# Expert units of 32 rows on four column groups, turned on VectorE, with gate and up in one matmul

**Trace summary.** How to read it: one execution, slowest core, us unless ns; L and a number is a source line. 1 busy time by engine, 2 the same in 40 slices (tenths; PEclk the granted TensorE clock), 3 DMA queues, 4 the chain that set the end, 5 groups by cost and what they waited for, 6 DMA issues and landing times.

```text
span 1166.4 us, 21822 instructions
## 1 busy us (share of the span) xinstructions
PE 1064.1 (91%) x8635; PEld 713.1 (61%) x8635; DVE 375.9 (32%) x885; ACT 244.3 (21%) x490; POOL 216.3 (19%) x306
## 2 busy tenths in 40 slices
PE   5999999999989989899999998946999999999992
PEld 4445764456745757677677754425776767777671
DVE  3100838967858656100000004344111111111110
ACT  4111232116755345200000002121101101011010
POOL 1000110201000000030000010011444444444442
PEclk9999999998989999999999999976999999999996
DMA  9642655336000256960200046076896997999964
GB/s 350 224 154 103 213 160 198 118 115 205 1 1 1 74 194 241 301 168 1 108 37 0 1 163 253 19 267 247 285 334 222 363 372 254 343 375 381 372 228 135
DMA packets 103858, 221.06 MB, mean 190 GB/s; under 512 B 9901, under 2 KB 18141, under 8 KB 103442
## 3 DMA queue, kind: packets, MB, share of 16 engines
q1 hardware_dynamic: 90048, 181.73, 43.3%
q0 software_dynamic: 13712, 38.19, 11.2%
q10 hardware_dynamic: 18, 0.04, 0.0%
HBM read 203.43 MB, written 19.13 MB: 191 GB/s over the span
## 4 chain that ended last, share of the span: by engine, by line
PE 80%; DVE 8%; ACT 4%; issue 3%; DMA 3%; POOL 0%; SPq 0%; DVEq 0%; ACTq 0%; POOLq 0%
PE ps L2153 18%; PE ps L2044 12%; PE ps L1697 10%; PE ps L2164 9%; PE ps L2055 6%; PE ps L2099 4%; PE ps L1725 3%; PE ps L1744 3%; PE ps L1658 2%; PE ps L1640 2%; DMA mem<-in_w_ada 2%; DMA mem<-in_x_sample 1%; PE ps L2158 1%; PE ps L1826 1%; ACT mem L988 1%
## 5 line engine op out<-in xcount | busy, mean ns | idle before, releaser
L2153 PEld LDWEIGHTS ps<-mem 128*64 128x64 f32 x3584 | 199.5, 138 | 25.0 <-issue 21.7
L2153 PE MATMUL ps<-mem 128*64 128x128 f32 x3584 | 210.5, 276 | 2.3 <-DVE mem L1602 0.9
L2044 PE MATMUL ps<-mem 128*128 128x320 f32 x512 | 139.2, 432 | 1.1 <-DVEq L1400 1.1
L2044 PEld LDWEIGHTS ps<-mem 128*128 128x128 f32 x512 | 97.2, 190 | 41.7 <-issue 1.3
L1697 PE MATMUL ps<-mem 128*128 128x512 f32 (+1 forms) x320 | 113.3, 514 | 1.8 <-ACT mem L948 0.9
L2164 PE MATMUL ps<-mem 128*64 128x512 f32 x448 | 107.1, 596 | 4.2 <-DVE mem L1616 1.2
L1697 PEld LDWEIGHTS ps<-mem 128*128 128x128 f32 x320 | 54.1, 190 | 58.6 <-issue 58.6
L761 POOL TENSOR_TENSOR mem<-mem 128x320 f32<-128x320 f32 x16 | 13.7, 858 | 389.8 <-DVEq L1441 389.8
L1640 PE MATMUL ps<-mem 128*128 128x128 f32 x432 | 64.9, 288 | 17.6 <-DVE mem L1469 7.5
L1438 DVE TENSOR_TENSOR mem<-mem,ps 128x320 f32<-128x320 f32 x32 | 15.6, 487 | 192.8 <-PE ps L2055 192.8
L1614 DVE TENSOR_TENSOR mem<-mem,ps 128x128 f32<-128x128 f32 x56 | 16.1, 288 | 189.3 <-PE ps L2153 189.3
(11 more groups left out here) (301 smaller groups left out, 1243.2 us busy)
## 6 DMA issues: line engine op xcount, KB each, us to landing
mem<-in_w_exp_gate SPq DMA_DIRECT2D x16, 2048.0 KB, 14.6
mem<-in_w_exp_up SPq DMA_DIRECT2D x16, 2048.0 KB, 17.7
mem<-in_w_exp_down SPq DMA_DIRECT2D x16, 2048.0 KB, 23.8
mem<-in_w_ada SPq DMA_DIRECT2D x12, 2048.0 KB, 14.6
mem<-in_w_in SPq DMA_DIRECT2D x9, 2048.0 KB, 14.0
mem<-in_cache_b_k SPq DMA_DIRECT2D x8, 1024.0 KB, 5.7
mem<-in_cache_b_v SPq DMA_DIRECT2D x8, 1024.0 KB, 8.8
mem<-in_w_out SPq DMA_DIRECT2D x2, 2048.0 KB, 12.0
```

The source lines that it names most:

```text
L2044: last = mm(b[:, 0:320], w[:, k, P * (m % 4):P * (m % 4) + P], hT[:, k, 320 * h:320 * h + 320], start=(k == 0), stop=(k == KD - 1))
L2153: last = mm(b[UNIT * h:UNIT * h + UNIT, 0:P], x_, w[:, k, 256 * h + P * c:256 * h + P * c + P], start=(k == 0), stop=(k == KD - 1), skip_g ...
```

**Timings so far.**

| what | value |
|---|---|
| time, median of 3 runs | 1163.79 us (1163.09 to 1164.67) |
| span of the profiled execution | 1166.4 us |
| TensorE busy | 1064.1 us, 91% of the span |
| VectorE, ScalarE, GpSimd busy | 375.9, 244.3, 216.3 us |
| DMA moved | 221.06 MB, mean 190 GB/s |
| units (scatters into the result) | 28 |

**Task.**

```python
for e in range(N_EXPERTS):                       # 16, d_model 1024, d_expert 512
    hidden = jax.nn.silu(hf @ w_gate[e]) * (hf @ w_up[e])
    y = y + gates[:, e:e + 1] * (hidden @ w_down[e])
...
x = x + g2 * grouped_moe(h, ...)                 # g2: one row for the prompt, one for each request
```

**Modification.** Units have 32 rows, gathered as four quarter rows on 128 partitions. VectorE turns them in 32x32 blocks, so the columns of the normalised rows, the router weights and the down weights are stored in a matching block order. TensorE computes gate and up of a unit in one set of 32 matmuls of 256 columns on four column groups, and the down product of the unit before in 16 of 256 columns. An expert has at least two units, and experts run group by group in turn. The g2 rows are no longer gathered: prompt rows are scaled with one resident g2 row, and sample rows are collected without g2 and finished at the end. Down weights load in four transfers of 32 partitions. Buffers of gather and scatter are doubled, and gate and up slots reload together.

```diff
-UNIT = 64
-UNITS = NE + 2 * TOK // UNIT
-HALF = D // 2
+UNIT = 32
+UNITS = 68
+MOST = TOK // UNIT + 1
+QRT = D // 4
...
-        hx = view(O_TMP, HALF)
-        hxT = view(O_TMP + 512, HALF, "p (c r) -> p c r", r=P)
-        sil = [view(O_TMP + 1024 + 128 * i, 128) for i in range(2)]
-        hid = [view(O_TMP + 1280 + 128 * i, 128) for i in range(2)]
-        hidT = [view(O_TMP + 1536 + 128 * i, 128) for i in range(2)]
-        yj = view(33792, HALF)
+        def gate_and_up(i):
+            apart = mw_at[3 * i + 1] - mw_at[3 * i]
+            return view(mw_at[3 * i], 2 * apart, "p (w n) -> p w n", w=2)
+
+        mw_gu = [gate_and_up(i) for i in range(3)]
+        mw_down = [mw[3 * i + 2].rearrange("p (k n) -> p k n", k=4) for i in range(3)]
+        hx = [view(O_TMP + QRT * i, QRT) for i in range(2)]
+        hxT = view(O_TMP + 512, QRT)
+        sil, hid, hidT = (view(O_TMP + 768 + 128 * i, 128) for i in range(3))
+        gate_row = [view(O_TMP + 2048 + QRT * i, QRT) for i in range(2)]
+        yj = [view(O_TMP + 2560 + QRT * i, QRT) for i in range(2)]
+        ysm = view(O_TMP + 3072, 1024)
+        g2_sample = view(O_F + SLAB, 1024)
...
+            def expert_of(n):
+                return EPG * (n % NG) + n // NG
+
+            def expert_part(n, w):
+
+                k, e = 3 * (n % 3) + w, expert_of(n)
+                if w == 2:
+                    src = a["w_exp_down"][0, e].rearrange("(q b j) n -> q j b n", q=4, j=UNIT)
+                    for q in range(4):
+                        sp.dma_start(mw_down[n % 3][UNIT * q:UNIT * q + UNIT], src[q]).then_inc(w_ld[k], 16)
+                else:
+                    src = a[("w_exp_gate", "w_exp_up")[w]][0, e].rearrange("(k p) n -> p k n", p=P)
+                    sp.dma_start(mw[k].rearrange("p (k n) -> p k n", k=KD), src).then_inc(w_ld[k], 16)
+
+            def hold(sm, val):
+                sp.wait_ge(sm, val)
+                sp.sem_inc(held["sp"], 1)
 
             sp.wait_ge(merge_read, 1)
             for w in range(3):
                 expert_part(0, w)
+            expert_part(1, 2)
+            sp.wait_ge(wo_done, 1)
             expert_part(1, 0)
-            sp.wait_ge(wo_done, 1)
             expert_part(1, 1)
-            expert_part(1, 2)
             expert_part(2, 0)
             sp.wait_ge(e_in, 1)
             expert_part(2, 1)
             sp.wait_ge(slots_ready, 1)
             sp.wait_ge(h2_st[0], 48)
             sp.wait_ge(h2_st[1], 32)
-            sp.wait_ge(hx_ld, 16)
+            sp.wait_ge(hx_ld[0], 16)
             sp.wait_ge(unit_w_ready, 1)
             expert_part(2, 2)
-            for e in range(3, NE):
-                for w, part_used in enumerate((gate_used, up_used, down_used)):
-                    sp.wait_ge(part_used, e - 2)
-                    expert_part(e, w)
+            for n in range(3, NE):
+                end = nc.sync.value_load(unit_0[0:1, n - 2:n - 1], min_val=2, max_val=UNITS)
+                hold(gu_full, end)
+                expert_part(n, 0)
+                expert_part(n, 1)
+                hold(down_full, end)
+                expert_part(n, 2)
...
+            def gather(u, p, column):
+
+                g.tensor_copy(idx_in[p], ids[:, column, 0:1].rearrange("p j a -> p (j a)")).then_inc(idx_in_ready, 1)
+                hold(idx_in_ready, u + 1)
+                pool.indirect_dma_start(hx[p], None, h2_quarters,
+                                        bass.IndirectOffsetOnAxis(ap=idx_in[p], axis=0)).then_inc(hx_ld[p], 16)
+
+            def scatter(u, p, column):
+
+                hold(y_ready, u + 2)
+                g.tensor_copy(idx_out[p], ids[:, column, 1:2].rearrange("p j a -> p (j a)")).then_inc(idx_out_ready, 1)
+                hold(idx_out_ready, u + 1)
+                pool.indirect_dma_start(y_quarters, bass.IndirectOffsetOnAxis(ap=idx_out[p], axis=0), yj[p], None,
+                                        compute_op=ALU.add).then_inc(y_st[p], 16)
...
+            with pool.Fori(1, pairs) as i:
+                for p in range(2):
+                    u = i * 2 + p
+                    hold(hxT_ready, u + 1)
+                    gather(u + 2, p, bass.ds(u + 2, 1))
+                    scatter(u - 2, p, bass.ds(u - 2, 1))
...
+            def unit(u, p, column):
+
+                hold(gu_full, u + 1)
+                s.activation(sil, bank(1, 128), ACT.Silu).then_inc(sil_done, 1)
+                if column.__class__ is not slice:
+                    hold(y_ready, u)
+                s.activation(gate_row[p], g2_quarters, ACT.Identity, scale=slot_a[:, column],
+                             bias=slot_b[:, column]).then_inc(gate_row_ready, 1)
...
+            act.wait_ge(y_all, 1)
+            for n in range(2):
+                act.dma_start(ysm[:, 512 * n:512 * n + 512], yd[SEQ:TOK, 512 * n:512 * n + 512]).then_inc(ysm_ld[n], 16)
...
+            def turn_x(v_, p, u):
+
+                hold(hx_ld[p], v_ * 16 + 16)
+                hold(gu_full, u)
+                v.transpose(hxT, hx[p]).then_inc(hxT_ready, 1)
+
+            def take_y(v_, p, u, settled=True):
+
+                hold(down_full, u + 1)
+                hold(gate_row_ready, u + 1)
+                if settled:
+                    hold(y_st[p], v_ * 16)
+                v.tensor_tensor(yj[p], bank(2, QRT), gate_row[p], ALU.mult).then_inc(y_ready, 1)
+
+            def product(u):
+
+                hold(sil_done, u + 1)
+                if u.__class__ is not int or u:
+                    hold(hidT_ready, u)
+                v.tensor_tensor(hid, sil, bank(1)[:, 128:256], ALU.mult).then_inc(hid_done, 1)
+
+            def turn_hid(u):
+
+                hold(hid_done, u + 1)
+                v.transpose(hidT, hid).then_inc(hidT_ready, 1)
...
+            with dve.Fori(2, pairs) as i:
+                turn_x(i, 1, i * 2 + 1)
+                product(i * 2)
+                take_y(i - 1, 1, i * 2 - 1)
+                turn_hid(i * 2)
+                turn_x(i + 1, 0, i * 2 + 2)
+                product(i * 2 + 1)
+                take_y(i, 0, i * 2)
+                turn_hid(i * 2 + 1)
...
-            def turn_x():
-                turn4(bank(0), [hx[:, P * c:P * c + P] for c in range(4)]).then_inc(x_full, 1)
-
-            def project(w, b, c, done):
-
+            def gate_up(n, u):
+
+                w, z = mw_gu[n % 3], bank(1, 2 * P).rearrange("p (w n) -> p w n", w=2)
                 for k in range(KD):
-                    x_ = hxT[:, k % 4, UNIT * (k // 4):UNIT * (k // 4) + UNIT]
-                    for h in range(2):
-                        last = mm(b[UNIT * h:UNIT * h + UNIT, 0:P], x_, w[:, k, 256 * h + P * c:256 * h + P * c + P],
-                                  start=(k == 0), stop=(k == KD - 1), skip_group_check=True)
-                last.then_inc(done, 1)
-
-            def turn_h(c):
-                tr(bank(5)[:, P * c:P * c + P], hid[c], ident).then_inc(hT_full[c], 1)
-
-            def down(w, c):
-
-                for h in range(2):
-                    for n in range(2):
-                        last = mm(bank(7)[UNIT * n:UNIT * n + UNIT, :], hidT[c][:, UNIT * h:UNIT * h + UNIT],
-                                  w[:, 2 * h + c, 512 * n:512 * n + 512], start=(c == 0 and h == 0), stop=(c == 1 and h == 1),
+                    for q in range(4):
+                        last = mm(z[UNIT * q:UNIT * q + UNIT], hxT[:, UNIT * k:UNIT * k + UNIT],
+                                  w[:, :, 512 * k + P * q:512 * k + P * q + P], start=(k == 0), stop=(k == KD - 1),
                                   skip_group_check=True)
-                return last
-
-            pe.wait_ge(hx_ld, 16)
-            turn_x()
-            for e in range(NE):
-                n = nc.tensor.value_load(unit_n[0:1, e:e + 1], min_val=1, max_val=TOK // UNIT)
-                at = nc.tensor.value_load(unit_0[0:1, e:e + 1], min_val=0, max_val=UNITS - 1)
-                part = [mw[3 * (e % 3) + w].rearrange("p (k n) -> p k n", k=4 if w == 2 else KD) for w in range(3)]
+                last.then_inc(gu_full, 1)
+
+            def down(n, u):
+
+                hold(hidT_ready, u + 1)
+                hold(y_ready, u + 1)
+                for k in range(4):
+                    for q in range(4):
+                        last = mm(bank(2, QRT)[UNIT * q:UNIT * q + UNIT], hidT[:, UNIT * k:UNIT * k + UNIT],
+                                  mw_down[n % 3][:, k, QRT * q:QRT * q + QRT], start=(k == 0), stop=(k == 3),
+                                  skip_group_check=True)
+                last.then_inc(down_full, 1)
+
+            for n in range(NE):
+                units = nc.tensor.value_load(unit_n[0:1, n:n + 1], min_val=2, max_val=MOST)
+                at = nc.tensor.value_load(unit_0[0:1, n:n + 1], min_val=0, max_val=UNITS - 2)
                 for w in range(2):
-                    pe.wait_ge(w_ld[3 * (e % 3) + w], 16 * (e // 3 + 1))
-                with pe.Fori(0, n) as i:
```

(177 more changed lines are left out.)

128 lines of the change are left out of this document (52 added, 76 removed).

**Forecast.** The prediction took weight loads to end last: DMA from about 815 us for some 265 to 275 us, weights ending near 1085, plus 10 and 22 us, a span near 1117 and a time of 1114 us, range 1080 to 1160.

**Outcome.** The edit cost 3.5% of the run time.

The changed kernel takes 1206.84 us (1202.39 to 1211.59), the kernel before 1163.44 us in the same comparison: a ratio of 1.035, 95% interval 1.033 to 1.038. The change costs 43 us. The profiled execution has a span of 1199.8 us.

A forecast was written before the change was run, and what follows sets the result against it.

The forecast's parts named there:

- the price of the weights: Expert stage, weight loads: 83.89 MB take 225 us, or 372 GB/s, as in the kernel before.
- The sum: DMA in the expert stage: weights 225 us plus gathers and scatters 60 us, some 265 to 275 us at share 1.04.
- the last expert: After the weights end near 1085 us, the last expert adds 10 us.
- the end of the program: After the last expert, the last scatter and copy-out keep their 22 us.
- the forecast span of 1117: Whole program: span near 1117 us, 49 us less than before, giving a time of about 1114 us.
- The named risk: Down weights in four transfers of 32 partitions at half rate: 5.6 us more per expert, about 1187 us; slower 0.11.
- The units are 48: Expert stage: units of 32 rows make about 48 or 49, where 64 rows needed 28.
- an estimate of 60: Expert stage, gathers and scatters: without gate-row gathers, about 13 MB in half-sized packets, 60 us.
- Gather and scatter cost GpSimd what they had cost: GpSimd per unit: gather 0.98 us, scatter 1.62 us, 4.6 us with index copies and gaps, 225 us in all.
- the forecast's path: Loads start about 815 us, weights end near 1085, last expert adds 10 us, last scatter and copy-out 22 us.
- a TensorE term: TensorE in the expert stage: 48 matmuls of 58 ns, 2.8 us per unit, 140 us for all units.

**Why the prediction was wrong.**

The prediction was 1114 us, between 1080 and 1160, with faster at 0.86; the time is 1206.84 us, 43 us slower than before.

**The main cause** is the way the down weights are loaded: four transfers that each write 32 neighbouring partitions. They run at about half the rate of the others. With these transfers changed to 32 partitions at every fourth place, and the columns of the gate and up matmuls reordered to match, the kernel took 1115.40 us; with the same reordered columns and 32 neighbours it took 1205.69 us. The two have the same bytes, issues and matmuls; each transfer reads other rows of the source, but that is not it: a version that reads the source in the changed kernel's own order and writes all 128 partitions (its rows land in another order, so its outputs differ) took 1111.99 us. Put alone into the kernel before, transfers of 32 neighbours raised 1166.29 us to 1242.67 (ratio 1.061).

**The step that failed: the price of the weights.** The sum took 225 us for 84 MB from rows where every weight transfer writes all 128 partitions, and carried it to transfers of 32. In the changed kernel the same bytes took 293 us of queue time. In the profiled execution TensorE's last wait for weights ended at 1156.8 us, where the forecast had the weights end near 1085; the last expert then took 22 us in place of 10 and the end of the program 21 in place of 22, which makes up the 83 us between the forecast span of 1117 and the measured 1199.8. From 840 to 1060 us the changed kernel loaded 55.41 MB, and the version whose down weights come in one transfer onto all 128 partitions 73.14 MB; at 6.29 MB an expert, that is 25.0 against 18.9 us, and 6.1 us times 13 experts make 79 of the 91 us by which the two differ. The rest was not taken apart.

**The named risk was the right one, at the wrong weight.** The prediction's strongest way to slower was this very transfer at half rate, 5.6 us more an expert and 1187 us. The measured rate is half (194 against 383 GB/s, worked out from queue times), and the time 20 us beyond that figure. No row of the kernel before shows a weight load to a part of the partitions, so this was an open price on the limiting resource, and 0.11 for slower was too small a chance for it. The range ended at 1160, below the time of a case that the text itself had priced.

**TensorE was mis-sized too, at a smaller cost.** The prediction had 48 matmuls of 58 ns a unit, 2.8 us. The price was right (57 ns at full granted clock in the version without later weight loads), the count was not: each of these float32 matmuls of the code stands twice in the records, 96 a unit, about 5.5 us. The trace of before shows it: 3,584 gate and up matmuls recorded for 28 units is 128 a unit, and the code has 64. Without the later weight loads the kernel still takes 1093.71 us, so TensorE is close to the weights where these run at full rate. In the changed kernel most of this hides behind the wait for weights; it shows in the units after the last weights (22 us in place of 10, the first 6 of them at a granted clock of 0.50).

**What held.** The units are 48. The gathers and scatters took 64 us of queue time against an estimate of 60. Gather and scatter cost GpSimd what they had cost. In the changed kernel the weights end last, as forecast.

**What was luck.** With the down weights in one transfer at full rate the kernel took 1115.48 us, 1.5 us from the forecast, but not by the forecast's path. There the loads ran out at about 1065 us, 20 us before the forecast's 1085. TensorE, which waited for no weights after 1007 us, went on until 1093, about 28 us behind the last weights where the forecast had 10. The two errors cancel: weights that ended sooner, and a TensorE term of half its true size.

**What it was not.** Not the four issues: four transfers onto 128 partitions took 1113.95 us. Not smaller packets, nor the later issue of the down part: both are in the version at 1115.48 us. The granted clock of 0.86 from 840 to 1060 us, where the kernel before had 1.00, goes with TensorE's waits for weights (59.5 us in that stretch): it is at its lower level, 0.50 (1.2 GHz), from 930 to 933 us, after TensorE ran out of weights, and at 1.00 (2.4 GHz) from 942 to 951, where TensorE is busy throughout. In the kernel without later loads it is 1.00 throughout (820 to 1060 us). The DMA engines stay at a share of 1.03 meanwhile, so the clock isn't what holds the loads back.

**What to carry to other kernels.**

Where loads set the end, price a transfer by its shape on both sides, not by its bytes: which partitions it writes and what its source counts first. A DMA share of 1.0 says that the engines are occupied, not that they are moving bytes at their rate, so read GB/s beside it. When a layout on chip asks for an awkward transfer, look for a permutation that another step takes for free: here the matmul reads its weight columns in pieces of 32 at no cost in time that shows (379 ns each at full granted clock with pieces and without), and the weights stay in natural order, which made a loss of 3.5% a gain of 4.4%.

**What the runs showed of the hardware.**

- Transfers of 512 KB onto 32 neighbouring partitions, one after another, ran at about 194 GB/s (worked out), onto every fourth partition with the other loads at a total of 376 to 377 GB/s. Halves of 64 neighbours gained little over quarters of 32 (ratios 1.047 and 1.061 to the kernel before). By the Trainium skill, SBUF — State Buffer, section Door 1: The DMA port swizzle, partitions 0 to 31 reach 8 of the 16 ports; the half rate here agrees. The Trainium skill, SBUF — State Buffer, section Can I just issue two DMAs to hit both halves?, says that only one transfer spanning all 128 partitions hits all ports; here 32 partitions with a step of four were enough for the full rate, and the measurement decides.
- Down transfers whose source has 4 as its outermost count left the mean DMA share at 0.64, with stretches at 0.26, and cost 250 us (1365.66 against 1111.99 us with 32 outermost), with the same destination and bytes. Only 4 and 32 were tried.
- Four column groups of 32 kept the price of a recorded matmul of 256 columns at 57 ns, as two groups of 64 did for 128 columns (58 ns), so four groups do overlap.
